# Additions of squares moved to VectorE, another order in the last unit, and p transposed over two bank pairs

**Profile.** One profiled execution on the slowest core, in us unless ns is written; L12 is line 12 of the kernel. 1 busy time (PEld: TensorE's weight loads), 2 busy tenths in 40 slices (PEclk: granted clock), 3 DMA queues, 4 the chain that ended last, 5 costly groups with the idle time before them and its releaser, 6 DMA issues.

```text
span 2060.3 us, 36767 instructions
## 1 busy us (share of the span) xinstructions
PE 1961.8 (95%) x14930; PEld 1942.8 (94%) x14930; DVE 1200.0 (58%) x1545; ACT 725.7 (35%) x1051; POOL 517.0 (25%) x352
## 2 busy tenths in 40 slices
PE   5899999999899999999999979999999989999898
PEld 5899999999889989999999979999999989999898
DVE  5756565656665784234435596565656575766524
ACT  6433333335242444021133263333333333334313
POOL 1222323232223242011131223232323223224121
PEclk9999999999999999999999999999999999999999
DMA  4132223226351432111131122322232464241212
GB/s 170 54 122 98 77 105 107 98 77 226 141 189 38 156 108 63 52 32 37 35 112 41 42 104 79 127 85 98 77 130 82 146 220 161 85 142 54 66 31 85
DMA packets 142831, 203.39 MB, mean 99 GB/s; under 512 B 5760, under 2 KB 116048, under 8 KB 139280
## 3 DMA queue, kind: packets, MB, share of 16 engines
q1 hardware_dynamic: 142736, 202.03, 28.8%
HBM read 147.10 MB, written 54.91 MB: 98 GB/s over the span
## 4 chain that ended last, share of the span: by engine, by line
PE 82%; DVE 10%; issue 2%; ACT 2%; POOL 2%; DMA 0%; DVEq 0%; POOLq 0%; ACTq 0%
PE ps L2275 57%; PE ps L2212 21%; DVE op_lo L1656 3%; DVE x L1729 1%; DVE wr_lo L1545 1%; PE ps L2246 1%; POOL wr_raw L827 1%; PE ps L2238 1%; DVE xl L1517 0%; PE ps L2496 0%; PE ps L2516 0%; POOL acc L814 0%; PE ps L2522 0%; POOL wr_raw L830 0%; DVE op_lo L1552 0%
## 5 line engine op out<-in xcount | busy, mean ns | idle before, releaser
L2275 PE MATMUL ps<-op_hi,wr_hi 128*128 128x264 f32 x3696 | 761.8, 287 | 81.8 <-DVE x L1729 38.7
L2275 PE MATMUL ps<-op_hi,wr_lo 128*128 128x264 f32 x3696 | 759.3, 287 | 0.0
L2275 PE MATMUL ps<-op_lo,wr_hi 128*128 128x264 f32 x3696 | 758.2, 287 | 0.0
L2275 PEld LDWEIGHTS ps<-op_hi,wr_hi 128*128 128x128 f32 x3696 | 581.9, 191 | 89.9 <-DVE x L1729 44.8
L2275 PEld LDWEIGHTS ps<-op_hi,wr_lo 128*128 128x128 f32 x3696 | 579.5, 191 | 0.0
L2275 PEld LDWEIGHTS ps<-op_lo,wr_hi 128*128 128x128 f32 x3696 | 578.8, 190 | 0.0
L1545 DVE TENSOR_TENSOR wr_lo<-wr_raw,wr_hi 128x512 fp32r<-128x512 f32 (+1 forms) x272 | 201.2, 759 | 324.9 <-POOL wr_raw L830 294.0
L827 POOL TENSOR_TENSOR wr_raw<-wpair 128x512 f32<-128x512 f32 (+1 forms) x68 | 89.8, 1321 | 930.2 <-PE ps L2275 907.6
L1044 ACT ACTIVATE wr_hi<-wr_raw 128x512 fp32r<-128x512 f32 (+1 forms) x272 | 167.5, 619 | 405.4 <-POOL wr_raw L827 177.0
L2212 PE MATMUL ps<-xh,wh 128*128 128x352 f32 x912 | 204.8, 330 | 0.9 <-DVE x L1729 0.6
L2212 PE MATMUL ps<-xh,wl 128*128 128x352 f32 x912 | 198.2, 323 | 0.0
(11 more groups left out here) (241 smaller groups left out, 1673.1 us busy)
## 6 DMA issues: line engine op xcount, KB each, us to landing
h_ops<-hq SPq DMA_DIRECT2D x22, 1848.0 KB, 7.0
op_raw<-h_ops SPq DMA_DIRECT2D x28, 1056.0 KB, 7.3
wpair<-in_w_ffn_up SPq DMA_DIRECT2D x22, 1024.0 KB, 5.1
wpair<-in_w_ffn_gate SPq DMA_DIRECT2D x21, 1024.0 KB, 9.0
wpair<-in_w_ffn_down SPq DMA_DIRECT2D x16, 1024.0 KB, 5.2
wst<-in_w_in SPq DMA_DIRECT2D x22, 512.0 KB, 3.7
op_raw<-h_ops SPq DMA_DIRECT2D x14, 792.0 KB, 5.6
wpair<-in_w_ffn_down SPq DMA_DIRECT2D x8, 768.0 KB, 4.4
```

Of the source, the lines that this page charges most:

```text
L2275: last = pe.matmul(ps[:, out + h, 0:TQ], w_[idx][:, m, :], x_[:, n, h * TQ:h * TQ + TQ], start=idx in (0, 1, 3) and m == 0 and w_ is wr_hi ...
```

**Starting point.**

| | before |
|---|---|
| median of 3 runs | 2065.67 us (2062.03 to 2072.31) |
| profiled execution, its own time | 2062.09 us |
| its span | 2060.3 us |
| TensorE busy | 1961.8 us (95%) |
| VectorE busy | 1200.0 us (58%) |
| ScalarE busy | 725.7 us (35%) |
| GpSimd busy | 517.0 us (25%) |

**Computes.**

```python
def rms_norm(x, g):
    return x * lax.rsqrt(jnp.mean(x * x, axis=-1, keepdims=True) + EPS) * g

def swiglu(x, wg, wu, wd):                      # D_FF = 2816
    return (jax.nn.silu(x @ wg) * (x @ wu)) @ wd

x = x + 0.5 * swiglu(rms_norm(x, n_f1), wg1, wu1, wd1)
h = rms_norm(x, n_mix) @ w_in                   # norm 1 of the kernel
# three mixers (gated MLP, short convolution, linear attention) on the columns of h
x = x + jnp.concatenate([y_a, y_b, y_c], axis=-1) @ w_o
x = x + 0.5 * swiglu(rms_norm(x, n_f2), wg2, wu2, wd2)
gate = jax.nn.sigmoid(rms_norm(x, n_ple) @ w_ple_gate)   # norm 3 of the kernel
x = x + gate * (p @ w_ple_proj)                 # D_PLE = 256
# and a final rms_norm
```

**Change tried.** GpSimd no longer adds the squares of norms 1 and 3; VectorE does, with one addition behind down unit 10 of 12, two behind unit 11, two after the first drain of the last unit, and two behind all splits of x. Norm 3 gets a second buffer of squares. In the last unit ScalarE squares tiles 4 and 5 first, and VectorE makes fewer low parts of x between the drains and more behind them. `norm_sums(1)` moves from the rank projection to step 1 of the projection behind it, and its spread from step 1 to step 4. For norm 3 the column sums go to bank 3. p is transposed through banks 4-5, 6-7 and 4-5 again, at steps 1, 3 and 7, and W_p is split in two pieces, of 128 columns and of the rest.

```diff
--- before.py
+++ after.py
@@ -265,7 +265,7 @@
                   3: at("acc3", [P, T], F32, OPS + SLOT + HOLE)}
         sq1 = [at(f"sq1{b}", [P, T], F32, OPS + (5 + b) * SLOT + HOLE) for b in range(2)]
         sq2 = at("sq2", [P, T], F32, RING + 6 * WOP)
-        sq3 = at("sq3", [P, T], F32, OPS + 2 * SLOT + HOLE)
+        sq3 = [at(f"sq3{b}", [P, T], F32, OPS + (2 + b) * SLOT + HOLE) for b in range(2)]
         assert RING + 6 * WOP + T * 4 <= SPARE + P
@@ -540,11 +540,19 @@
         def sq_of(norm, j):
-            return {1: sq1[j % 2], 2: sq2, 3: sq3}[norm]
+            return {1: sq1[j % 2], 2: sq2, 3: sq3[j % 2]}[norm]
         def y_out(t):
             return wpst[:, t % 2, :] if t % 4 < 2 else wst[t % 2][:].rearrange("p a b -> p (a b)")
+
+        def p_ps(g):
+
+            b = (4, 6, 4)[g]
+            return ps[:, b:b + 2, :]
+
+        def sums_bank(norm):
+            return 3 if norm == 3 else 6
         X_BANKS = (2, 4, 0, 2, 4, 2, 6, 2, 6)
@@ -842,7 +850,6 @@
             def ffn(f):
                 u = UNITS * f
-                norm = 2 * f + 1
                 if f == 0:
                     w_sums(u)
                 w_sums(u + 1)
@@ -851,10 +858,6 @@
                     w_sums(u + 3, i)
                 for w in range(DOWN_UNITS):
                     w_sums(u + UP_UNITS + w)
-                    if w == DOWN_UNITS - 2:
-                        add_square(norm, 1)
-                for j in range(2, KT):
-                    add_square(norm, j)
             pool.memset(ones[:], 1.0).then_inc(ones_set, 1)
             pool.memset(eps[:], EPS).then_inc(ones_set, 1)
@@ -1003,9 +1006,9 @@
             def square(norm, j):
                 before = (KT - 1) * (norm - 1)
-                if norm == 1 and j > 2:
+                if norm != 2 and j > 2:
                     act.wait_ge(sq_added, before + j - 2)
-                if norm > 1 and j > 1:
+                if norm == 2 and j > 1:
                     act.wait_ge(sq_added, before + j - 1)
                 act.activation((sum_of[norm] if j == 0 else sq_of(norm, j))[:], x[:, j, :], ACT.Square
                                ).then_inc(sq_set, 1)
@@ -1017,7 +1020,7 @@
                     sums_ = ss
                 else:
                     act.wait_ge(rs_cols, norm)
-                    sums_ = ps[:, 6, :]
+                    sums_ = ps[:, sums_bank(norm), :]
                 act.activation(rcol[:, 0:NTILE], sums_[:, 0:NTILE], ACT.Sqrt, bias=eps[:], scale=1.0 / d)
                 act.activation(rcol[0:dec, NTILE:NTILE + 1], sums_[0:dec, NTILE:NTILE + 1], ACT.Sqrt,
                                bias=eps[0:dec], scale=1.0 / d).then_inc(rms_set, 1)
@@ -1075,7 +1078,7 @@
                 w = min(4 * P, T - 4 * P * g)
                 act.wait_ge(p_full, g + 1)
-                act.activation(hp_hi[:, :, 4 * P * g:4 * P * g + w], ps[:, 4:6, 0:w], ACT.Copy).then_inc(p_hi, 1)
+                act.activation(hp_hi[:, :, 4 * P * g:4 * P * g + w], p_ps(g)[:, :, 0:w], ACT.Copy).then_inc(p_hi, 1)
             def t4_hi(f):
@@ -1161,11 +1164,14 @@
                         h_part_hi(u, 5 + idx)
                     if last_of_chunk(u) and idx >= 2:
                         h_part_hi(u + 1, (idx if idx > 3 else 5 - idx) - 2)
-                    if before > 0 and idx in (1, 3):
+                    if 0 < before < NQ - 1 and idx in (1, 3):
                         act.wait_ge(dve_rd, drained(u, 0))
                         square(norm, 2 * (before - 1) + idx // 3)
                     if before == NQ - 1:
                         if idx == 0:
+                            act.wait_ge(dve_rd, drained(u, 0))
+                            square(norm, KT - 4)
+                            square(norm, KT - 3)
                             act.wait_ge(prod, made(u, 0))
                             for j in range(KP):
                                 x_hi(norm, j)
@@ -1449,14 +1455,15 @@
             for j in range(KT):
                 if j == 0:
                     p_hi_round(0)
+                    p_hi_round(1)
                     act.wait_ge(p_in, 48)
-                    act.activation(wph[:], wpst[:], ACT.Copy).then_inc(wp_hi, 1)
-                    p_hi_round(1)
+                    act.activation(wph[:, :, 0:P], wpst[:, :, 0:P], ACT.Copy).then_inc(wp_hi, 1)
+                    norm_roots(3)
                     p_hi_round(2)
-                    norm_roots(3)
                 elif j < KT - 1:
                     split_hi(u_ple[j + 1])
                 if j == 0:
+                    act.activation(wph[:, :, P:d], wpst[:, :, P:d], ACT.Copy).then_inc(wp_hi, 1)
                     norm_copies(3)
                 if j < KT - 1:
                     act.wait_ge(free[SET_A], released[SET_A][g_gate[j][1]])
@@ -1529,6 +1536,14 @@
                 dve.reciprocal(ricol[:, 0:NTILE], rcol[:, 0:NTILE])
                 dve.reciprocal(ricol[0:dec, NTILE:NTILE + 1], rcol[0:dec, NTILE:NTILE + 1]
                                ).then_inc(inv_set, 1)
+
+            def add_square(norm, j):
+
+                dve.wait_ge(sq_set, KT * (norm - 1) + j + 1)
+                if j > 1:
+                    dve.wait_ge(sq_added, (KT - 1) * (norm - 1) + j - 1)
+                dve.tensor_tensor(sum_of[norm][:], sum_of[norm][:], sq_of(norm, j)[:], ALU.add
+                                  ).then_inc(sq_added, 1)
             def w_op_lo(u, idx, i=0):
@@ -1739,18 +1754,28 @@
                     if last_of_chunk(u) and idx >= 3:
                         h_part_lo(u + 1, idx - 3)
                     if last:
-                        if idx in (2, 3):
-                            x_lo(norm, 2 * idx - 4)
-                            x_lo(norm, 2 * idx - 3)
-                        elif idx == 4:
-                            x_lo(norm, 4)
+                        if idx == 0:
+                            add_square(norm, KT - 4)
+                            add_square(norm, KT - 3)
+                        elif idx == 2:
+                            x_lo(norm, 0)
+                            x_lo(norm, 1)
+                        elif idx == 3:
                             split_lo(*((u_gl, rank) if f == 0 else (u_ple[0],)))
-                        elif idx == 5:
-                            x_lo(norm, 5)
-                            split_lo(u_va[0] if f == 0 else u_ple[1])
+                        elif idx in (4, 5):
+                            x_lo(norm, idx - 2)
                 if last:
-                    x_lo(norm, KT - 2)
-                    x_lo(norm, KT - 1)
+                    for j in range(KP, KT):
+                        x_lo(norm, j)
+                    if f == 0:
+                        split_lo(u_va[0])
+                    add_square(norm, KT - 2)
+                    add_square(norm, KT - 1)
+                elif w == DOWN_UNITS - 3:
+                    add_square(norm, 1)
+                elif w == DOWN_UNITS - 2:
+                    add_square(norm, 2)
+                    add_square(norm, 3)
             def first_gate_end(f):
@@ -2122,17 +2147,23 @@
                 w = min(4 * P, T - 4 * P * g)
                 cs = slice(4 * P * g, 4 * P * g + w)
                 dve.wait_ge(p_hi, g + 1)
-                dve.tensor_tensor(hp_lo[:, :, cs], ps[:, 4:6, 0:w], hp_hi[:, :, cs].bitcast(F32), ALU.subtract
+                dve.tensor_tensor(hp_lo[:, :, cs], p_ps(g)[:, :, 0:w], hp_hi[:, :, cs].bitcast(F32), ALU.subtract
                                   ).then_inc(p_lo, 1)
+
+            def wp_part_lo(n, cs):
+
+                dve.wait_ge(wp_hi, n + 1)
+                dve.tensor_tensor(wpl[:, :, cs], wpst[:, :, cs], wph[:, :, cs].bitcast(F32), ALU.subtract
+                                  ).then_inc(wp_lo, 1)
             for j in range(KT):
                 if j == 0:
                     p_lo_round(0)
-                    dve.wait_ge(wp_hi, 1)
-                    dve.tensor_tensor(wpl[:], wpst[:], wph[:].bitcast(F32), ALU.subtract).then_inc(wp_lo, 1)
                     p_lo_round(1)
+                    finish_norm(3)
                     p_lo_round(2)
-                    finish_norm(3)
+                    wp_part_lo(0, slice(0, P))
+                    split_lo(u_ple[1])
                     dve.wait_ge(r_set, 4)
                 elif j < KT - 1:
                     split_lo(u_ple[j + 1])
@@ -2142,6 +2173,8 @@
                 if j > 0:
                     dve.wait_ge(gate_sig, j)
                 dve.tensor_tensor(blocks(tg[:]), src, blocks(r[:]), ALU.mult).then_inc(free[SET_A], 1)
+                if j == 0:
+                    wp_part_lo(1, slice(P, d))
                 src = result(g_proj[j])
                 dve.wait_ge(gate_sig, j + 1)
                 if j > 0:
@@ -2230,12 +2263,12 @@
                     if k in hooks:
                         hooks[k]()
-            def sums(column_sums, rows_sem, rows_val, signal, c0=0):
+            def sums(column_sums, rows_sem, rows_val, signal, c0=0, bank=6):
```

(19 more changed lines are left out.)

**Effect.** The edit saved 1.2% of the run time.

| | before | after |
|---|---|---|
| median | 2065.83 us (4 runs, 2062.03 to 2072.31) | 2043.72 us (4 runs, 2042.59 to 2044.57) |
| ratio | | 0.9879 (95% interval 0.9863 to 0.9896) |
| span of the profiled execution | 2060.3 us | 2042.8 us |
| mean granted clock in it | 0.985 | 0.981 |
| TensorE busy | 1961.8 us | 1962.7 us |

The kernel is faster: 22.1 us by the medians, 25 us by the ratio. The two profiled executions differ by 17.5 us only.

What follows compares the result with a forecast made beforehand. TensorE, busy 95% of the span, was taken to set the time. 14.7 us idle plus 4 clock minus 2 new waits on VectorE gave 16.7 us of gain: 2049 us predicted, range 2042 to 2058.

Steps and rivals of the forecast that it cites:

- That VectorE is late because of GpSimd's additions: Around the last feed-forward units: two VectorE splits take 5.36 us beside a GpSimd square addition, 2.53 elsewhere, so banks free late.
- 3 us for a collision: On VectorE: the time it would no longer lose each time its splits meet a GpSimd addition.
- That the same cause makes the gaps of the second stage: Second feed-forward stage and p transposes: GpSimd's additions also cause TensorE's idle 4.1, 2.8 and 3.0 us there.
- That the waits of the p rounds go: At the p transposes: rounds stop waiting for each other, which removes most of 3.0 us.
- The idle term of the sum: Around both last feed-forward units and the p transposes: 14.7 us of TensorE idle time counted as gain.
- 2 us of new waits on VectorE: TensorE's new short waits on VectorE, subtracted from the gain: 2 us.
- The addition cost: On VectorE: one addition of squares takes about 1.3 us, like a split of the same 1,056 columns.
- The strongest way to the other side: Last unit: additions ahead of early drains delay TensorE; 18 us per stage eat the gain, about 2069 us; chance of slower 0.03.
- The clock term: In the three stretches holding the idle time: higher granted clock wins 4 us, of at most 6.8.

**Why the prediction was right in its direction and its idle time, and too small in its size.**

**The cause and the size of the outcome.** The change makes the kernel 25 us faster (ratio 0.9879, 0.9863 to 0.9896; in a second measurement 0.9881). Most of it is idle time of TensorE around the last down unit of each feed-forward stage and at the transposes of p: 14.7 us in the profile before, 0.6 us in the profile after. At the first stage GpSimd's additions of squares made that idle time, since they slow VectorE. At the second it was several things together, and the traces show no loss there from additions on GpSimd. With a higher clock in the same two places the traces account for 16.6 to 18.3 us. The 7 to 8 us beyond that lie in executions that were timed and not traced. They go with a higher mean granted clock (0.9820 in place of 0.9777), but where they arise is not shown.

The runs side by side. The gaps are TensorE's waits of over 0.25 us in the two places, the time there is that between the starts of the same matmuls in every trace (the 5,501st and the 6,001st, the 13,851st and the 14,401st), the gain is (1 - ratio) x 2069 us, the clock is the mean over the timed executions:

| kernel | gaps, first stage | gaps, second stage | time there | gain | granted clock |
|---|---|---|---|---|---|
| before (two traces) | 4.8 us | 9.9 us | 80.3 + 93.3, 80.3 + 91.6 us | 0 | 0.9767 (22), 0.9777 (13), 0.9779 (10) |
| changed (two traces) | 0 | 0.4 us | 73.8 + 81.5 us, both | 24.6 to 25.0 us | 0.9820 (4), 0.9820 (4) |
| changed, additions on GpSimd | 6.0 us | 1.8 us | 80.8 + 80.7 us | 11.6 us | 0.9777 (10) |
| changed, old order of the last unit | 0.6 us | 1.2 us | 74.8 + 79.4 us | 19.4 us | 0.9802 (6) |
| changed, p through one bank pair | 0 | 5.1 us | 73.8 + 85.6 us | 20.5 us | 0.9828 (5) |
| before, second buffer of squares alone | 4.9 us | 9.6 us | 83.9 + 91.8 us | 3.3 us | 0.9783 (10) |

The times of one trace hold its clock too. The 83.9 us are the same work as the 80.3 above, at a clock of 0.87 in place of 0.96 from 740 to 780 us. Differences of some 3 us between two single traces therefore say little.

**That VectorE is late because of GpSimd's additions: right, and shown for the first stage.** With all 14 additions put back on GpSimd and everything else of the change kept, 13 of 25 us are lost (11.6 us of gain left) and the first stage idles 6.0 us again. The trace accounts for about half of that: 7.0 us more at the first place, 0.8 us less at the second. Two weight splits take 5.48 us beside GpSimd's additions and 1.05 us without them, four low parts of x take 9.40 us beside them and 5.00 us without. That is 2.2 us for each addition. The sum reckoned 3 us for a collision, from two splits of 5.36 us in place of 2.53; those stood beside one whole addition and the end of the one before. The Trainium skill, GPSIMD Engine Reference, Key points, states that GpSimd shares its SBUF interfaces with VectorE and contends with VectorE instructions that have two SBUF inputs; both kinds of split have two, and this trace agrees. The same section calls VectorE structurally about twice as fast at elementwise work: an addition takes 2.47 us on GpSimd and 1.3 on VectorE here.

**That the same cause makes the gaps of the second stage: too broad.** There the changed kernel with its additions on GpSimd idles 1.8 us only, of 9.9, and takes no longer than with them on VectorE (80.7 and 81.5 us), though the splits are as slow as at the first stage (5.48 and 9.40 us). The page before the change already spoke against it: in the stretch that holds the 4.1 us gap VectorE was busy for 7.99 of 15.5 us. One part was the single buffer of squares: ScalarE waited 6.3 us for an addition ahead of the high parts of the next weights, and with a second buffer alone the 4.1 us gap fell to 1.8. Yet this alone won almost nothing in the trace (9.6 us of gaps in place of 9.9), since the wait at the second round of p grew from 2.7 to 4.9 us. VectorE's splits are one chain that ends in the split of p; the time won early in it appears at its next consumer, until the second bank pair takes that wait away. At this stage the parts of the change have to be there together; which of the others are needed beside the buffer and the bank pair was not tried part by part.

**That the waits of the p rounds go: right, and worth more than put down.** I had 3.0 us for them. With p through one bank pair, at the steps of before, and the rest changed the wait is 4.6 us, the second place takes 4.1 us longer and the kernel loses about 4 us (ratio 0.9901 for 0.988; the interval of 0.9866 to 0.9935 doesn't exclude less).

**The idle term of the sum: right.** I counted 14.7 us and 2 us of new waits on VectorE. The traces show 14.1 us removed, 0.6 us left. The addition cost was put at 1.3 us from a split of the same length and measured 1.3. The strongest way to the other side, that additions between the early drains would hold TensorE and cost more than they win, did not come true: the waits are 0.44 us in all.

**The clock term: the step that failed.** The sum counted 4 us for a lower granted clock, read from the three stretches of one execution that hold idle time, and nothing for the rest of the program. In those places the size was about right: the traces show 18.3 and 16.6 us less between the same matmuls, some 4 and 2 us more than the idle time, and the sum forecast 16.7. But the timed executions show 25.0 and 24.6 us, so 7 to 8 us lie outside of what was summed. What goes with them is the clock over the whole execution. Its mean rises from 0.9777 (13 executions) to 0.9820 (4), which cuts the shortfall, (1 - clock) x span, from 46.1 to 36.8 us: 9.3 us, where 4 were counted.

Those 9.3 us are an upper bound for the clock's share, and idle and clock together, 14.1 + 9.3 = 23.4 us, are one for the sum of both. At the start of the program a low clock cost no time that the traces show: the clock of the first 60 us, in which TensorE idles for 23 us, was 0.91 and 0.80 in the two traces of the kernel before, and the one at 0.80 was 1.5 us ahead behind them. Over the 45 executions of the kernel before in the experiments (35 beside the other kernels, ten timed against them), 1 us more of shortfall goes with about 0.5 us more of time. By that the 9.3 us would be some 5 us, an estimate. The pair of profiled executions does not show the term: that of before, 2062.1 us, had a clock of 0.985, above each of those 45 (0.973 to 0.982), and that of the changed kernel had 0.981, so between these two the mean clock falls. The forecast was a gain of 16.7 us and 25 were measured; by the ratio the changed kernel stands at 2065.7 x 0.9879 = 2040.7 us, below the range's lower end of 2042 (its own median, 2043.7 us, is inside).

**What stays open.** Where in the program the other executions lose their time is not shown: two executions of either kernel are traced, and those differ by only 17.5 and 18.3 us. The traces show some of what varies. From 740 to 800 us the three traces of kernels with the old first stage have clocks of 0.97, 0.97 and 0.91, up to 5.4 us of shortfall in 60 us, and the four traces of kernels with their additions on VectorE have 1.00. Yet the kernel with additions on GpSimd had its 6.0 us of gaps at a clock of 1.00, so a gap puts the clock at risk and doesn't always cost it. Over whole executions the mean clock does not follow the gaps either: with p through one bank pair it is 0.9828 with 5.1 us of gaps, the highest of all. And not all of the risk is gaps. In the changed kernel the clock is 0.67 and 0.50 in 1913 to 1921 us with TensorE busy throughout, right behind 18 one-column matmuls; with the old order of the last unit it stayed at 1.00 behind the same matmuls. Near 1,050 us the last of four such groups takes 3.60 us in five of the eight traces and 1.99 in three, with both kernels on either side; the same 500 matmuls took 77.0 us in one trace of the kernel before and 72.4 in the other. The Trainium skill, TensorE: Matmul & The Clock Gate, "Part 1: The HAM clock gate", puts it that the throttled state is the default and activity releases it; these falls came while the profile counts TensorE as busy all the time, so the busy share alone does not tell whether the clock holds. The order by deadline could not be priced: its run removes 1.4 us of waits, its ratio of 0.9906 has an interval (0.9875 to 0.9937) that holds that of the full change, and its trace takes 1.1 us less in the two places than the changed kernel's.

**What to carry to other kernels.**

Elementwise work on GpSimd is not free because GpSimd has time: where VectorE runs two-input instructions on SBUF at the same moment, each GpSimd addition cost VectorE about 2.2 us ((5.48 - 1.05) / 2 and (9.40 - 5.00) / 2), more than the 1.3 us of making the addition itself. That price is paid in time only where TensorE waits for VectorE behind it: at the second stage the slow splits cost nothing in the trace. Look for it in the timeline as one group of VectorE instructions whose mean doubles in some places. When a wait on a chain is removed, follow that chain to its next consumer before counting the gain: with the buffer alone 2.3 us were won and given back at the next bank wait. Read a clock term from many executions' mean clock and not from one profile, above all when that profile is among the fastest, and take the shortfall as an upper bound of the time.

**What the runs showed that I had not expected.**

- One program's executions differ by 16 us (2059 to 2075) on one chip; the clock of the two ends is 0.982 and 0.974. The clock tells only part: another execution took 2072.55 us at 0.981.
- Granted clock falls without idle time: 0.50 over 4 us with TensorE busy for all of it, behind 18 one-column matmuls. Not every execution does it: one group of 18 took 3.60 us in five traces and 1.99 us in three.
- A VectorE split of 384 columns that takes 0.5 us can take 2.7 us beside a GpSimd addition (5.48 us for two): it takes as long as the addition it meets.
